# SSD scan held feature-major: GpSimd multiplies the decays by the scores, DVE renews the state head by head out of PSUM

### What is the reference?

```python
def step(h, inp):                                  # ssd_scan, one chunk of c tokens
    xc, dtc, bc, cc = inp
    cum = jnp.cumsum(dtc * a, axis=1)
    xdt = xc * dtc[..., None]
    diff = cum[:, :, None, :] - cum[:, None, :, :]
    lmat = jnp.where(tri, jnp.exp(jnp.where(tri, diff, 0.0)), 0.0)
    cb = jnp.repeat(jnp.einsum('btgn,bsgn->btsg', cc, bc), hg, axis=-1)
    ...
    y = jnp.einsum('btsh,bshp->bthp', cb * lmat, xdt) \
        + jnp.einsum('bthn,bhpn->bthp', ch, h) * jnp.exp(cum)[..., None]
    decay_out = jnp.exp(cum[:, -1:, :] - cum)
    h = h * jnp.exp(cum[:, -1])[:, :, None, None] \
        + jnp.einsum('bshn,bshp->bhpn', bh * decay_out[..., None], xdt)
    return h, y
...
y, new_ssd = ssd_scan(xs, dt, a, ...)              # even_layer
y = y + xs.astype(F32) * W["ssd_d"][e].astype(F32)[:, None]
y = y.reshape(b, s, SSD_INNER) * jax.nn.silu(z_b.astype(F32))
y = rms_norm(y, W["ssd_norm_w"][e]).astype(h.dtype)
```

### Which lines change?

y is now kept feature-major. `inter` and `intra` have the state and x dt as weights and give y transposed; D x comes as a product of `convT` with a diagonal of D, added in PSUM; z is used as it lies, so the turns of z and y go. The exponential of the cumulative sum is needed along the columns: DVE spreads the sums of all heads over a masked tile (`heads`), four products with K=32 spread them over the square, and ScalarE takes their exponential (`from_start`, E) in four pieces. The mask is no product any more: DVE caps the difference at 0 and masks the scores. DVE makes the differences head by head (16 instructions), and renews the state head by head (16 instructions), from PSUM; the decayed copy of the state is gone. GpSimd multiplies the exponentials by the scores. The sum of squares crosses partitions, so it is a product with ones (`sum`), and the root and the reciprocal are of 128x128; DVE applies them with the norm weights in 8 instructions (`put_y`).

```diff
+            order += [("cb", i + 1), ("xs", i + 1), ("inter", i), ("cum0", i + 1), ("cum1", i + 1)]   # last chunk: sp, inter
+            order += [("intra", i), ("upd", i)] + ([("sum", i - 1)] if i else [])
 # TensorE
+   for q in range(4):                                              # end of cb
+       mm(nc, e.ps[row(q), b, 288:288 + P], S.dta[:, i:i + 3, :].rearrange("p i h -> p (i h)")[:, 4 * q:4 * q + 32], e.F["tri"], True, True)
-   for hh in range(8):                                             # cum0, cum1
-       mm(nc, e.ps[:, b + hh // 4, ...], S.dta[:, i, hd:hd + 1].broadcast_to([P, P]), e.F["tri"], hh % 4 == 0, False)
-       if hh % 4 == 3:
-           last = mm(nc, e.ps[:, b + hh // 4, :]..., e.identb, e.B["later"]..., False, True)
+   pe.wait_ge(heads_ready, i + 1)
+   for q in (0, 1) if u == "cum0" else (2, 3):
+       last = mm(nc, e.ps[:, b + q % 2, :], ones[row(q), :], heads[row(q), :, :], True, True)
-   last = mm(nc, e.ps[:, b + g, :], S.convT[:, 10 + g, tok], h[:, g * 512:(g + 1) * 512], True, True)    # inter
+   for j in range(8):
+       last = mm(nc, e.ps[:, b + j // 4, j % 4 * P:(j % 4 + 1) * P], h[:, j * P:(j + 1) * P], S.convT[:, 10 + j // 4, tok], True, True)
-   last = mm(nc, e.ps[:, b + hd // 8, ...], L[:, i % 2, hd // 8, hd % 8, :], xdt[:, i % 2, ...], True, True)   # intra, 16 heads
+   mm(nc, out_j, diag_d[:, j, :], S.convT[:, j, tok], j % 4 == 0, False)                                # 8 x j
+   for x in range(2):
+       last = mm(nc, out_j[x * SP_:(x + 1) * SP_, :], xdt[:, i % 2, hd * SP_:(hd + 1) * SP_], L[:, i % 2, hd // 8, hd % 8, :], False, j % 4 == 3)
+   last = mm(nc, e.ps[:, b, 0:P], ones, sq[:, j, :], j == 0, j == 7)                                    # sum, 8 x j
 # ScalarE
+   for c in range(2):                                              # from_start
+       for x in range(2):
+           last = nc.scalar.activation(E[half, i % 2, ...], src[half, :, x, :], ACT.Exp)
+   nc.scalar.activation(sq, y[:, i % 3, :, :], ACT.Square).then_inc(y_squared, 1)
 # GpSimd
-   nc.gpsimd.tensor_tensor(v(hdec[:, :]), v(h[:, :]), bc(sm[:, i % 2, 2, :]), ALU.mult).then_inc(hdec_ready, 1)
-   link(nc.gpsimd.tensor_tensor(v(x), v(x), bc(e.ssd_row[:, 2, :]), ALU.mult))
-   link(nc.gpsimd.tensor_tensor(yi, yi, xsb[:, i % 3, :], ALU.add))
+   nc.gpsimd.tensor_tensor(L[:, k, c, :, :], L[:, k, c, :, :], cc[:, k, c * P:(c + 1) * P]..., ALU.mult).then_inc(W_pool, 1)
 # DVE
-   nc.vector.tensor_tensor(L[:, k, c, :, :], both(f"cum{c}", i)..., cc[:, k, 256 + 8 * c:264 + 8 * c]..., ALU.subtract)
-   nc.vector.tensor_tensor(L[:, k, c, :, :], L[:, k, c, :, :], cc[:, k, c * P:(c + 1) * P]..., ALU.mult)
+   nc.vector.tensor_tensor(heads[:, :, :], e.ps[:, b, 288:288 + P]..., e.F["fold"][:, 0:4]..., ALU.mult).then_inc(heads_ready, 1)
+   dve.wait_ge(taken[f"cum{c}", "act"], i + 1)
+   for x in range(8):
+       last = nc.vector.tensor_scalar(L[:, k, c, x, :], src[:, x, :], cc[:, k, 256 + 8 * c + x:257 + 8 * c + x], 0.0, ALU.subtract, ALU.min)
-   nc.vector.tensor_tensor(h..., both("upd", i)..., hdec..., ALU.add).then_inc(taken["upd", "dve"], 1)
+   for hd in range(SH):
+       last = nc.vector.scalar_tensor_tensor(h[:, cols], h[:, cols], sm[:, k, 2, hd:hd + 1], both("upd", i)[:, hd // 8, ...], ALU.mult, ALU.add)
-   nc.vector.tensor_tensor(S.convT[:, 0:8, i * P:(i + 1) * P], both("yT", i)..., e.vec[:, s:s + 8]..., ALU.mult)
+   for j in range(8):                                              # put_y
+       nc.vector.scalar_tensor_tensor(S.convT[:, j, i * P:(i + 1) * P], y[:, i % 3, j, :], e.vec[:, norm_w + j:norm_w + j + 1], ss[:, i % 2, :], ALU.mult, ALU.mult)
```

More of the change, by code:

```diff
@@ L1693, in block_ssd_scan @@
 def block_ssd_scan(nc, e, S):
-    UNITS = ("z", "inter", "intra", "upd", "yT")
-    AHEAD = ("cb", "xs", "cum0", "cum1")
+    FIRST = ("cb", "xs", "cum0", "cum1")
     R, tok_s = TS, slice(TP, T)
     row = lambda q: slice(32 * q, 32 * (q + 1))
-    TAKERS = {"sp": ("dve", "act"), "st": ("act",), "su": ("dve",), "out": ("act",), "kept": (), "cb": ("dve", "act"), "xs": ("act",), "cum0": ("dve",), "cum1": ("dve",), "z": ("act",), "inter": ("dve",),
-              "yT": ("dve",), "intra": ("dve",), "upd": ("dve",)}
+    TAKERS = {"sp": ("dve", "act"), "st": ("act",), "su": ("dve",), "out": ("act",), "kept": (), "cb": ("dve", "act"), "xs": ("act",), "cum0": ("dve", "act"), "cum1": ("dve", "act"), "inter": ("dve",),
+              "intra": ("dve",), "upd": ("dve",), "sum": ("dve",)}
     with ExitStack() as ctx:
@@ L1707, in block_ssd_scan @@
         ones = e.F["tri"][:, P - 1:P].broadcast_to([P, P])
[L1708 to L1712, removed]
+        xdt, xdt2, E = (sb(s, [P, 2, SI]) for s in ("x_dt", "x_dt_decayed", "decay_from_start"))
+        y, diag_d, heads = sb("gated_T", [P, 3, 8, P]), sb("d_diagonal", [P, 8, P]), sb("cum_by_head", [P, 4, P])
+        L, xsb, sq = e.scan_decay, e.scan_xs[:, 0:2, :], e.scan_xs[:, 2, :].rearrange("p (j t) -> p j t", j=8)
+        h = S.h
+        ss, norm_w = sb("y_norm", [P, 2, P]), VEC["ssd_norm"][0]
         xz, xdt_s, xdt2_s, y_s = sb("x_z_samples", [P, 512]), sb("x_dt_samples", [P, 256]), sb("x_dt_decayed_samples", [P, 256]), sb("y_samples", [P, 256])
@@ L1726, in block_ssd_scan @@
         st_out = e.stored["ssd_states0"]
-        names = ("small_ready", "decays_ready", "L_ready", "W_ready", "xdt_ready", "xdt2_ready", "hdec_ready", "y_gated", "y_squared", "var_ready", "std_ready", "yn_ready", "h_ready")
-        small, decays, L_ready, W_ready, xdt_ready, xdt2_ready, hdec_ready, y_gated, y_squared, var_ready, std_ready, yn_ready, h_ready = \
+        names = ("small_ready", "decays_ready", "L_ready", "W_ready_pool", "xdt_ready", "xdt2_ready", "y_gated", "y_squared", "var_ready", "std_ready", "h_ready", "d_ready",
+                 "dta_padded", "heads_ready")
+        small, decays, L_ready, W_pool, xdt_ready, xdt2_ready, y_gated, y_squared, var_ready, std_ready, h_ready, d_ready, dta_padded, heads_ready = \
             (new_sem(nc, "scan_" + s) for s in names)
-        order = [(u, 0) for u in AHEAD]
+        order = [(u, 0) for u in FIRST]
         for i in range(NTP):
-            order += [(u, i + 1) for u in AHEAD if i + 1 < NTP] if i + 1 < NTP else [("sp", 0)]
-            order += [(u, i if u != "yT" else i - 2) for u in UNITS if not (u == "yT" and i < 2)]
+            if i + 1 < NTP:
+                order += [("cb", i + 1), ("xs", i + 1), ("inter", i), ("cum0", i + 1), ("cum1", i + 1)]
+            else:
+                order += [("sp", 0), ("inter", i)]
+            order += [("intra", i), ("upd", i)] + ([("sum", i - 1)] if i else [])
         pair = {ui: 2 * (n % 4) for n, ui in enumerate(order)}
@@ L1736, in block_ssd_scan @@
         keep, spare, wide_bank = 4, 6, 0
-        last_units = [("yT", NTP - 2, [0]), ("out", 0, [2]), ("kept", 0, [keep])]
+        last_units = [("out", 0, [2]), ("kept", 0, [keep])]
         for m in range(DB // 2):
-            last_units += [("st", 2 * m, [spare]), ("st", 2 * m + 1, [spare]), ("su", m, [wide_bank, wide_bank + 2])]
-        last_units.append(("yT", NTP - 1, [spare]))
+            last_units += [("st", 2 * m, [spare]), ("st", 2 * m + 1, [spare])] + ([("sum", NTP - 1, [wide_bank])] if m == 0 else []) + [("su", m, [wide_bank, wide_bank + 2])]
         for u, i, banks in last_units:
@@ L1867, in _ @@
                     elif u == "intra":
                         pe.wait_ge(xdt_ready, i + 1)
[L1869 to L1873, removed]
+                        if i == 0:
+                            pe.wait_ge(d_ready, 1)
@@ L1878, in _ @@
                             last = mm(nc, e.ps[:, b + g, :], bt[:, i % 2, g * P:(g + 1) * P], xdt2[:, i % 2, g * 512:(g + 1) * 512], True, True)
-                    elif u == "yT":
-                        pe.wait_ge(yn_ready, i + 1)
+                    elif u == "sum":
+                        pe.wait_ge(y_squared, i + 1)
                         for j in range(8):
-                            last = nc.tensor.transpose(e.ps[:, b + j // 4, (j % 4) * P:(j % 4 + 1) * P], y[:, i % 3, j * P:(j + 1) * P], e.ident)
+                            last = mm(nc, e.ps[:, b, 0:P], ones, sq[:, j, :], j == 0, j == 7)
                     else:
@@ L1906, in copies, with from_start, decay @@
                     act.wait_ge(done["xs"], i + 1)
-                    if i >= 3:
-                        act.wait_ge(y_gated, i - 2)
-                    nc.scalar.copy(xsb[:, i % 3, :].rearrange("p (b n) -> p b n", b=2), both("xs", i)).then_inc(taken["xs", "act"], 1)
+                    if i >= 2:
+                        act.wait_ge(xdt_ready, i - 1)
+                    nc.scalar.copy(xsb[:, i % 2, :].rearrange("p (b n) -> p b n", b=2), both("xs", i)).then_inc(taken["xs", "act"], 1)
                     act.wait_ge(small, i + 1)
-                    nc.scalar.activation(sm[:, i % 2, :, :], sm[:, i % 2, :, :], ACT.Exp).then_inc(decays, 1)
```

(118 more changed lines are left out.)

45 lines of the change are left out of this document (17 added, 28 removed).

### What did one profiled run look like?

One profiled execution on the slowest core, in us unless ns is written; L12 is line 12 of the kernel. 1 busy time (PEld: TensorE's weight loads), 2 busy tenths in 40 slices (PEclk: granted clock), 3 DMA queues, 4 the chain that ended last, 5 costly groups with the idle time before them and its releaser, 6 DMA issues. The chain is left out here.

```text
span 1684.3 us, 27825 instructions
## 1 busy us (share of the span) xinstructions
PE 1557.0 (92%) x11737; PEld 1296.0 (77%) x11737; DVE 771.6 (46%) x1255; ACT 629.2 (37%) x1203; POOL 421.4 (25%) x261
## 2 busy tenths in 40 slices
PE   4899988999999899999999959998999999979897
PEld 4588766666666689999987738776999998965666
DVE  3443311465666576650098855233421422048533
ACT  4334211455555452222246543333430421226521
POOL 1142001111000022331189835121121121203422
PEclk9999998999999999999999989998999999999999
DMA  9322336412111011111110156112100135220222
GB/s 326 120 87 51 81 103 166 125 58 87 65 51 52 2 30 51 38 51 38 30 38 27 39 146 222 54 54 89 40 26 13 38 89 152 86 101 1 91 91 78
DMA packets 125921, 129.95 MB, mean 77 GB/s; under 512 B 16824, under 2 KB 100202, under 8 KB 125670
## 3 DMA queue, kind: packets, MB, share of 16 engines
q1 hardware_dynamic: 125190, 127.56, 24.4%
q0 software_dynamic: 608, 0.63, 0.3%
HBM read 107.05 MB, written 23.18 MB: 77 GB/s over the span
## 5 line engine op out<-in xcount | busy, mean ns | idle before, releaser
L154 PE MATMUL banks<-h_T_rest,w_ssd_high 128*128 128x352 f32 x480 | 156.0, 325 | 0.0
L154 PE MATMUL banks<-h_T_high,w_ssd_high 128*128 128x352 f32 x480 | 155.8, 325 | 0.0
L154 PE MATMUL banks<-h_T_high,w_ssd_rest 128*128 128x352 f32 x480 | 155.2, 323 | 0.0
L154 PE MATMUL banks<-out_even_w_high,mix_parts 128*128 128x512 f32 x384 | 121.9, 395 | 8.9 <-DVE out_even_w_rest L2355 8.9
L154 PE MATMUL banks<-h_T_high,w_qk_high 128*128 128x352 f32 x384 | 125.5, 327 | 0.6 <-issue 0.6
L154 PE MATMUL banks<-h_T_high,w_qk_rest 128*128 128x352 f32 x384 | 123.3, 321 | 0.0
L154 PE MATMUL banks<-h_T_rest,w_qk_high 128*128 128x352 f32 x384 | 123.2, 321 | 0.0
L1403 DVE TENSOR_REDUCE pe_T<-banks 128x1 f32<-128x512 f32 (+7 forms) x108 | 81.9, 764 | 37.4 <-PE banks L154 36.8
L1630 POOL TENSOR_TENSOR w_ssd_rest<-w_ssd,w_ssd_high 128x1024 fp32r<-128x1024 f32 x20 | 58.8, 2941 | 137.1 <-ACT w_ssd_high L1583 137.1
L154 PEld LDWEIGHTS banks<-out_even_w_high,mix_parts 128*128 128x128 f32 x384 | 73.0, 190 | 25.6 <-issue 10.4
L1320 ACT ACTIVATE p_att<-banks,pe_T 128x512 f32<-128x512 f32 (+7 forms) x128 | 86.2, 680 | 15.7 <-DVE pe_T L1403 14.8
(11 more groups left out here) (532 smaller groups left out, 3650.4 us busy)
## 6 DMA issues: line engine op xcount, KB each, us to landing
w_mod_late<-in_w_mod_dram SPq DMA_DIRECT2D x8, 2048.0 KB, 8.1
w_ssd<-in_w_in_even_dram SPq DMA_DIRECT2D x20, 512.0 KB, 3.9
w_mod_rows<-in_w_mod_dram SPq DMA_DIRECT2D x4, 2048.0 KB, 21.2
w_qk<-in_w_in_odd_dram SPq DMA_DIRECT2D x16, 512.0 KB, 3.9
xin<-in_x_prompt_dram SPq DMA_DIRECT2D x8, 512.0 KB, 12.0
cmp_w<-in_nsa_cmp_w_dram SPq DMA_DIRECT2D x8, 512.0 KB, 8.3
silu_z_T<-in_state_ssd_dram SPq DMA_DIRECT2D x8, 512.0 KB
out_dram<-silu_z_T SPq DMA_DIRECT2D x8, 512.0 KB, 4.1
```

The source lines that it names most:

```text
L154: return nc.tensor.matmul(out, lhsT, rhs, start=start, stop=stop, skip_group_check=True)
```

### What were the times without the change?

| what | before |
|---|---|
| median of three runs | 1685.81 us |
| the profiled execution: time, span | 1686.15 us, 1684.3 us |
| granted TensorE clock, mean of the span | 0.975 |
| PE, DVE, ACT, POOL busy in the span | 92%, 46%, 37%, 25% |
| x dt of the first chunk, of the eighth (GpSimd) starts | 840.0 us, 945.3 us: 15.04 us a chunk |
| first product of the decays with x dt (TensorE) starts | 854.0 us |
| last square of the normed rows (ScalarE) starts | 977.4 us |

### Did it help?

The edit cost 0.63% of the run time.

The changed kernel takes 1694.23 us, the median of five runs (1693.7 to 1703.18), for 1685.81 before. The ratio of the means is 1.0063, with a 95% interval of 1.0037 to 1.0088: the change makes the kernel slower by 0.6%. The profiled execution took 1696.58 us, its span is 1694.9 us, for 1684.3 before. In the span DVE is busy 777.7 us (771.6 before), GpSimd 398.4 (421.4), ScalarE 629.2 as before.

A forecast was written before the change was run, and what follows sets the result against it. The prediction took DVE, at about 15.3 us a chunk, to bound the scan: 16.3 us a chunk for 15.04, times 8, 10 us more, start and end about level, so 1696 us, range 1684 to 1712.

The forecast's parts named there:

- TensorE about level, 13.5 to 15.5 us a chunk: Steady stage of the scan: TensorE, at 14.36 of 15 us, would take 13.5 to 15.5 if 64-row halves overlap.
- DVE from 12.5 to 15.3 us, by small instructions: Steady chunk: 9.5 us of DVE work leaves, 12.2 us comes, mostly small instructions, so DVE goes from 12.5 to 15.3 us.
- DVE then is the bound: Steady chunk: DVE, at about 15.3 us, sets the chunk's time and waits a little, giving about 16.3 us.
- 16.3 us a chunk for 15.04, times eight: All eight chunks of the scan: each grows from 15.04 to about 16.3 us, 10 us more in total.
- Start and end about level: Start and end of the scan stage: about the same time as before, nothing added to the 10 us.
- The other side, small instructions near 0.2 us: Rival: DVE's small instructions overlap, DVE under 13.5 us, TensorE at 13.7 sets a 14.3 us chunk: 1680 us; faster 0.17.

### Why the forecast came out right, and where its reasons did not

The forecast was 1696 us, slower, with a range of 1684 to 1712; measured were 1694.23, for 1685.81 before. The main cause is that the chunks of the scan grew: the seven from the first state update to the last took 8.6 us more. In the four steady ones (4.2 us) the ring that carries one chunk to the next lasts 17.10 us for 16.03: DVE's leg (state, scalings, sums, until TensorE may spread the next chunk's sums) grew from 5.6 to 7.6 us, the rest shrank only from 10.5 to 9.5. In the chunk to the third update and in the last, TensorE is never idle and its own list of products grew, from 14.25 to 15.25 us and from 12.72 to 15.60. Two runs bear this out where nothing else got in the way: with the products of `intra` regrouped the chunk to the third update fell from 15.25 to 13.21 us, and, with TensorE's waits filled, one addition for the sixteen state updates took the chunk to the second update from 15.18 to 13.47. In a steady chunk every run that took something out of the ring lengthened something else, so there the ring is read from the traces.

- *TensorE about level, 13.5 to 15.5 us a chunk.* The sum held, at its upper end: TensorE is busy 15.42 us of a steady chunk, for 15.39 before. But the products of D and of x dt (`intra`) were taken at their bare cost, on the condition that the halves of 64 rows run together. They do so in one run of a kind: thirty-two such instructions took 1.97 us, as long as sixteen full-width ones (2.05). Alternating, all of them take 6.3 us, with the diagonals issued first 3.9. This term was mis-sized by 2.4 us, and it lies in the ring as well as in TensorE's own list.
- *DVE from 12.5 to 15.3 us, by small instructions.* The sizes of the new instructions held: 4.23, 3.16 and 2.19 us were measured for the differences, state updates and scalings, for 4.5, 3.5 and 2.2, and 0.95 for the reciprocal as forecast. The 12.5 us were those of a 15 us window, and a steady chunk of before is 16.03: DVE went from 13.57 to 14.86 us a chunk, 1.3 us more and not 2.8.
- *DVE then is the bound.* This step failed: with the differences made by two instructions, 1.8 us less of DVE a chunk, the chunk stayed at 17.10 us, and DVE's wait for TensorE grew by just that, from 0.83 to 2.61 us.
- *16.3 us a chunk for 15.04, times eight.* The 15.04 us were a mean over unlike chunks; a steady one took 16.03, the early ones 14.2 and the last 12.7. The difference of 1.07 us for 1.26 was near, but it came by the ring, and the last chunk alone gave 2.9 of the 8.6 us. With one addition for the state updates the last chunk still took 15.60 us with TensorE never idle: it is TensorE's list that grew there, not DVE's.
- *Start and end about level.* They were not. From the last update on 2.2 us were added; most of that is the update itself, 3.16 us for 1.23, and with one addition in its place the stretch took 40.0 us for 40.07 before. At the start the halved clock cost about 5 us in the profiled execution: with it the first update came 27.45 us after the first product, with TensorE's first waits filled 21.6, with those waits left but the clock low for only 3 us 22.8, and before 22.96.
- *The clock stood in no term.* In the changed kernel TensorE waits 1.7 us a chunk before the spread, for 0.6 before. In its trace and in those of three of the variants the granted clock fell to its lower level (1.2 of 2.4 GHz) in some chunk ahead of the last: in the first, or, with the start filled, in the third, or, with fewer DVE instructions, in the fourth, some 6 us each time, and with `intra` regrouped in most. With those waits filled, no chunk before the last had one, in two traces. The wait alone does not settle it: four chunks of the changed kernel have it at a clock of 1.0 (888 to 952 us). So the forecast total agreed partly by chance: a smaller loss of the ring, a loss by the clock and one in the last chunk that were left out, and an earlier start of the scan in the traces of the change, by 2.7 to 4.7 us, which the one trace of before cannot explain fully.
- *The other side, small instructions near 0.2 us.* The state updates came to that, 3.16 us for sixteen, and the differences to 0.26; since neither DVE's total nor TensorE's alone set the steady chunk, it would not have been enough.

Why no single repair helped: in the changed kernel the scalings sit in the gap behind GpSimd's gate (the product of y with silu of z). With the state renewed by one addition, they began earlier, ran beside that gate and took 3.98 us for 2.19, which took back 1.8 of the 1.9 us gained, and the chunk was 17.03 us. Moved behind the reciprocal, beside two other GpSimd passes, they took 4.29 and the chunk was 17.0. No run took GpSimd's pass away with all else kept, but the trace shows where the time goes: the first of the eight took 2.14 us and ended 0.15 us behind the gate, and the other seven then took 0.26 each.

The Trainium skill, "VectorE: DVE Perf Modes", section on the TRN2 errata, gives a DVE instruction that reads PSUM 120 cycles beside one for each element, at 0.96 GHz; by that 128 columns are an estimated 258 ns and 64 are 192. The trace agrees: 4.23 us for sixteen are 264 ns each, 3.16 us are 198. For SBUF operands the same table has 58 cycles, by which the scalings would be 194 ns each; measured are 2.19 us for eight, 274, and the measurement decides.

### What carries over to other kernels?

Find the ring that leads from one chunk to the next and time its legs, engine by engine; work cut beside it only lengthens a wait, and an engine that is 86% busy need not be the bound. A series of instructions that takes 2.19 us alone may take twice that when it is moved beside a GpSimd pass, so price a new order with the neighbours it will have. Where a change gives the matrix engine new waits, allow for the clock too.

### What did the runs show of the hardware?

- DVE's scalings read two operands from SBUF and took 2.19 us alone, 3.98 to 5.40 for the same eight beside GpSimd's passes in the steady stage; the first of them alone took up to 2.14 us, until the pass beside it had ended. The state updates read one from SBUF and one from PSUM, and took 3.16 us with GpSimd's gate running beside them. The Trainium skill, "SBUF — State Buffer", section "SBUF: two separate sides", has DVE and GpSimd share one port pair, which a DVE instruction with two SBUF inputs needs and one of the two holds to its end; the trace agrees.
- Products of 128x128 weights that alternate with pairs of 128x64 ones took 0.79 us a triple; the same products in two runs of one kind took 0.49 us.
- A shorter list of products brought longer waits: with `intra` at 3.9 us TensorE waited up to 4.0 us in a steady chunk, the clock fell to 0.5 in most of them, and they took 17.9 to 19.7 us for 17.1.
